# Four modulation tiles in flight instead of two, and the dots spread over eight up rounds, in a hybrid decoder layer on eight cores

### Which function is being tuned?

```
sc = silu(c)
mod = sc @ w_ada[l] + b_ada[l]                    # 1024 -> 9 * 1024
sh1, sc1, gt1, sh2, sc2, gt2, sh3, sc3, gt3 = split(mod, 9)
n1 = modulate(rmsnorm(h, g_ffn1), sh1, sc1)
h = h + 0.5 * gt1 * ((silu(n1 @ w1) * (n1 @ w3)) @ w2)      # F = 2816, all 512 tokens
n = modulate(rmsnorm(h, g_mix), sh2, sc2)
...                                               # two attentions, gates, w_out with gt2
n3 = modulate(rmsnorm(h, g_ffn2), sh3, sc3)
h = h + 0.5 * gt3 * ((silu(n3 @ w1b) * (n3 @ w3b)) @ w2b)
```

### What was edited?

`ada_ring` becomes four tiles of 4 KB per partition. Two lie where the old two lay; the two new ones lie on tiles 20 and 21 of `mid` (`mid_at + 4096 * (KF - 4 + i)` for i = 2, 3), which are also the places of `first_raw[4]` and `first_raw[5]`. There are four semaphores `ada_in` instead of two. GpSimd's queue issues tiles 0 and 1 as before, waits for the last split of the first chunks (`lo_done`, KD) ahead of tile 2, and from tile 4 on waits for the dot t - 4. The 56 dots are put into rounds 2 to 9, seven in each; round 10 has none. In a round two stand at the start, one after `lo1(2i+2)`, two between the products of the first and the second tile with Silu, two at the end.

```
-ADA_UPTO = [ADA_TILES * i // (UP_PAIRS - 2) for i in range(UP_PAIRS - 1)]
-ADA_ROUNDS = [range(0)] * 2 + [range(ADA_UPTO[i], ADA_UPTO[i + 1]) for i in range(UP_PAIRS - 2)]
+ADA_UPTO = [ADA_TILES * i // (UP_PAIRS - 3) for i in range(UP_PAIRS - 2)]
+ADA_ROUNDS = [range(0)] * 2 + [range(ADA_UPTO[i], ADA_UPTO[i + 1]) for i in range(UP_PAIRS - 3)] + [range(0)]
...
-        ada_ring = sb("ada_ring", [P, 2, D])
+        ada_ring = [sb(f"ada_ring{i}", [P, D]) for i in range(2)]
...
         mid = sb("mid", [P, KF, 2, S], F32R)
+        ada_ring += [sb(f"ada_ring{i}", [P, D], at=mid_at + 4096 * (KF - 4 + i)) for i in (2, 3)]
...
-        ada_in = [sem(f"ada_in{r}") for r in range(2)]
+        ada_in = [sem(f"ada_in{r}") for r in range(4)]
...
             for t in range(ADA_TILES):
-                if t >= 2:
-                    pool.wait_ge(ada_sum, t - 1)
-                pool.dma_start(ada_ring[:, t % 2, :], ada_rest[t]).then_inc(ada_in[t % 2], 16)
+                if t >= 4:
+                    pool.wait_ge(ada_sum, t - 3)
+                elif t >= 2:
+                    pool.wait_ge(lo_done, KD)
+                pool.dma_start(ada_ring[t % 4][:], ada_rest[t]).then_inc(ada_in[t % 4], 16)
...
                     for t in tiles:
-                        dve.wait_ge(ada_in[t % 2], 16 * (t // 2 + 1))
+                        dve.wait_ge(ada_in[t % 4], 16 * (t // 4 + 1))
                         at = 2 * KD + t
-                        dot(ada_ring[:, t % 2, :], mod[:, at:at + 1], ada_sum)
+                        dot(ada_ring[t % 4][:], mod[:, at:at + 1], ada_sum)
 
                 ada(ADA_ROUNDS[i][:2])
                 if i >= 2:
                     lo1(2 * i + 2)
-                ada(ADA_ROUNDS[i][2:4])
+                ada(ADA_ROUNDS[i][2:3])
                 for t in range(2):
                     dve.wait_ge(w3_tiles, 2 * i + t + 1)
                     dve.wait_ge(silu_done, 2 * i + t + 1)
                     v.tensor_tensor(nt[:, t, :], nt[:, t, :], ps[:, 4 * (i % 2) + 2 + t, :], ALU.mult).then_inc(mul_done, 1)
+                    if t == 0:
+                        ada(ADA_ROUNDS[i][3:5])
...
-                ada(ADA_ROUNDS[i][4:])
+                ada(ADA_ROUNDS[i][5:])
```

### Where does the old version spend its time?

How to read it: one execution, slowest core, us unless ns; L and a number is a source line. 1 busy time by engine, 2 the same in 40 slices (tenths; PEclk the granted TensorE clock), 3 DMA queues, 4 the chain that set the end, 5 groups by cost and what they waited for, 6 DMA issues and landing times.

```text
span 628.4 us, 8473 instructions; the slowest of 8 cores (618.7 to 628.4 us)
## 1 busy us (share of the span) xinstructions
PE 575.0 (91%) x3123; PEld 456.0 (73%) x3123; DVE 306.8 (49%) x480; ACT 172.3 (27%) x233; POOL 78.3 (12%) x105
## 2 busy tenths in 40 slices
PE   2699999999899699997799999989999999689985
PEld 2688888878687588885688888979778976466621
DVE  3499764656656458556321221587268851311101
ACT  4433533113123032233021212454442432210000
POOL 2000010111111111111000000639620000000000
PEclk9999999999899899999799999989999999989999
DMA  8994566757657576756466563110773599999995
GB/s 231 334 336 173 135 199 184 204 181 241 234 169 252 193 253 210 275 185 234 187 195 207 170 213 96 57 69 5 250 283 123 192 305 339 342 339 343 335 327 220
DMA packets 24376, 138.52 MB, mean 220 GB/s; under 512 B 2832, under 2 KB 3088, under 8 KB 12048
## 3 DMA queue, kind: packets, MB, share of 16 engines
q1 hardware_dynamic: 16272, 108.62, 51.9%
q0 software_dynamic: 8064, 29.36, 14.2%
HBM read 137.71 MB, written 0.26 MB: 220 GB/s over the span
## 4 chain that ended last, share of the span: by engine, by line
PE 48%; DMA 29%; DVE 9%; issue 8%; SPq 3%; ACT 2%; DVEq 0%; POOLq 0%; ACTq 0%
DMA ada_ring<-ada_rest 22%; PE ps L1232 9%; PE ps L1046 7%; PE ps L1048 7%; PE ps L1047 7%; DMA ring<-stream 5%; DVE ada_ring L710 5%; SPq L339 3%; PE ps L1102 2%; PE ps L1103 2%; PE ps L1107 2%; PE ps L1187 2%; PE ps L1188 2%; PE ps L1189 2%; DMA h<-xT 2%
## 5 line engine op out<-in xcount | busy, mean ns | idle before, releaser
L1046 PE MATMUL ps<-n_hi,w_hi 128*128 128x512 f32 x312 | 123.4, 395 | 9.1 <-DVE w_lo L750 9.1
L1047 PE MATMUL ps<-n_lo,w_hi 128*128 128x512 f32 x312 | 122.8, 394 | 0.0
L1048 PE MATMUL ps<-n_hi,w_lo 128*128 128x512 f32 x296 | 116.2, 392 | 0.0
L750 DVE TENSOR_TENSOR w_lo<-raw,w_hi 128x2048 fp32r<-128x2048 f32 x29 | 66.4, 2290 | 88.6 <-ACT w_hi L503 88.6
L710 DVE SCALAR_TENSOR_TENSOR ada_ring<-ada_ring,sc 128x1024 f32<-128x1024 f32 x56 | 67.7, 1223 | 72.1 <-DMA ada_ring<-ada_rest 71.6
L1046 PE MATMUL ps<-mid,w_hi 128*128 128x512 f32 (+1 forms) x208 | 75.2, 362 | 7.1 <-DVE w_lo L750 7.1
L503 ACT ACTIVATE w_hi<-raw 128x2048 fp32r<-128x2048 f32 x29 | 55.4, 1912 | 84.5 <-PE ps L1048 84.2
L1046 PEld LDWEIGHTS ps<-n_hi,w_hi 128*128 128x128 f32 x312 | 59.2, 190 | 23.8 <-issue 11.4
L1047 PE MATMUL ps<-mid,w_hi 128*128 128x512 f32 (+1 forms) x208 | 74.8, 359 | 0.0
L1048 PE MATMUL ps<-mid,w_lo 128*128 128x512 f32 (+1 forms) x208 | 74.6, 359 | 0.0
L1047 PEld LDWEIGHTS ps<-n_lo,w_hi 128*128 128x128 f32 x312 | 59.4, 191 | 12.1
(11 more groups left out here) (246 smaller groups left out, 733.3 us busy)
## 6 DMA issues: line engine op xcount, KB each, us to landing
ring<-stream SPq DMA_DIRECT2D x59, 1024.0 KB, 17.5
ada_ring<-ada_rest POOLq DMA_DIRECT2D x56, 512.0 KB, 5.3
raw<-up SPq DMA_DIRECT2D x18, 1024.0 KB, 6.5
raw<-down SPq DMA_DIRECT2D x11, 1024.0 KB, 5.3
slab<-ada_head SPq DMA_DIRECT2D x8, 1024.0 KB, 22.4
first_raw<-first_up SPq DMA_DIRECT2D x8, 512.0 KB, 19.8
h<-xT SPq DMA_DIRECT2D x4, 512.0 KB, 11.1
ring<-xw SPq DMA_DIRECT2D x1, 800.0 KB, 8.2
```

The lines of the kernel that those rows point to most:

```text
L750: v.tensor_tensor(w_lo[u % 2][:], raw[u % 2][:], w_hi[u % 2][:].bitcast(F32), ALU.subtract).then_inc(lo_done, 1)
L1046: pe.matmul(dst, whi, xhi, start=first, stop=False, skip_group_check=True)
L1047: pe.matmul(dst, whi, xlo, start=False, stop=False, skip_group_check=True)
L1048: return pe.matmul(dst, wlo, xhi, start=False, stop=last, skip_group_check=True)
```

### What were the times without the change?

| what | us |
|---|---|
| median of 3 runs (lowest, highest) | 629.11 (628.85, 678.81) |
| the profiled execution's own time | 629.97 |
| its slowest core (5), span | 628.4 |
| its other cores, spans | 618.7 to 626.2 |
| busy TensorE / VectorE / ScalarE / GpSimd, core 5 | 575.0 / 306.8 / 172.3 / 78.3 |
| TensorE waiting for `w_lo` (L1046 on L750), core 5 | 16.2 in 6 waits |
| VectorE waiting for modulation tiles (L710), core 5 | 71.6 in 23 waits |

### Faster or slower?

New time over old: 0.9694, so faster.

Over the executions beside each other, the changed kernel took 607.39 us in the median (606.99 to 613.42) against 628.98 for the kernel before: ratio 0.9694, 95% interval [0.9655, 0.9733]. Three more rounds on another chip gave 0.9665 [0.9647, 0.9683]. The forecast was 609 us, in a range of 603 to 617. Both ratios leave out slow executions, more than 1.5% above the fastest with some cores at a lower clock: 678.81 us of the kernel before on the first chip, and on the second 641.39 of the kernel before (one of seven) and 618.1, 618.5 and 632.9 of the changed kernel (three of six).

The account below looks back on a forecast made before the run. TensorE was held up by waits for `w_lo` behind late tiles. Core 5 would gain 23.0 us to 605.4, but core 3, gaining 17.4, would be slowest at 607.4; plus 1.6 gives 609 us, range 603 to 617.

Parts of the forecast that it names:

- What bounds it: Up stage: TensorE waits 16.2 us for `w_lo`, because VectorE's split stands behind dots waiting for tiles requested only two dots earlier.
- The gain on core 5, 23.0 us: Up stage of core 5: 21.35 us of excess over the stall-free matmul pace, plus 1.7 us for the clock after 301.93.
- the ideal way: First `mm3` matmul to the norm without stalls, summed from matmul counts and paces: 313.6 us.
- Part 1: Four buffers in the up stage: requests at least 9.2 us old at use, so all tile waits go at zero cost.
- the slack of 5.5 to 6: Microseconds by which VectorE's low-part splits in an up-stage round may be late before TensorE waits for them.
- rival (b): Up stage: tiles landing late in bursts leave part of the gain unrealised; 616 to 620 us, range 612 to 622, chance 0.12.
- Traffic: Up-stage rounds need 5.8 MB in 21.8 us, 265 GB/s, against a capacity taken as 339 to 343.
- Part 2: Seven dots in each of rounds 2 to 9: no delay; emptying round 10 removes a 5.79 us stall, already in the 23.0.
- Part 3: GpSimd's new wait ahead of tile 2 costs zero: the last first split ends at 66.7, its first issue is at 67.45.
- The slowest core: Each core gets its own gain; core 3, gaining 17.4 us, becomes slowest at 607.4, plus 1.6 gives 609 us.
- rival (e): Unbroken TensorE work on all cores is granted a lower clock, 0.90 in the mean over 312 us: 642 us, chance 0.02.
- The tail shifts as a block: The tail from about 503 us on starts by TensorE's releases, so it moves earlier with the norm.

Follow-up runs that it names:

- E7: The kernel before (two buffers, old places of the dots) with its dots in eight rounds of seven, none in round 10; ratio 1.0188 to the kernel before.
- E1: The changed kernel (four buffers, eight rounds) with the dots at their old places; way 313.6 us, median 631.0 us on a chip granting 0.81 over long stretches.
- E4: The changed kernel without the loads of tiles 4 to 55, so its output is wrong; way 313.5 to 313.6 us, profiled execution 613.44 us.
- E3: The changed kernel with three buffers instead of four; way 313.6 us at full clock, median 631.0 us on a chip granting 0.81 over long stretches.
- E5: The changed kernel with all seven dots of a round ahead of its W1 split; 609.7 us in the median, ratio 0.9682 to the kernel before.
- E6: The changed kernel with a second, unread 512 KB load beside each of tiles 4 to 39; ratio 1.0168 to the kernel before.
- E2: The changed kernel's rounds and places of the dots on the old two buffers; median 657.3 us beside 652.9 of the kernel before.
- the last batch: Four buffers in old places, three buffers, two buffers in new places, rerun at 0.81 clock: 664.2, 663.3, 677.5 us; kernel before 665.9.

### Why was the prediction right, point by point?

- **What bounds it: right.** The stalls were tile waits behind which the split stood, and the deeper ring alone takes them away (E7 against E1). E4 shows that removing the loads altogether gives the same up stage.
- **The gain on core 5, 23.0 us: measured 23.0,** idle and clock together, from 336.6 to 313.6 us of way, and the sum of 313.6 us for the ideal way holds on every core at full clock. The start of the norm moved by 24.1 us (405.0 to 380.9); 1.1 of them are an earlier first matmul, of which the prediction says nothing. The stretches at 1.2 GHz behind the stalls went with them, as forecast: 1.00 from 68 to 385.
- **Part 1, the age of requests: right in mechanism and size.** The landing was taken as 8 with 13 as the upper bound and measured as 7.9 in the median and 12.6 at most; tile waits are 1.0 us where under 10 were forecast; the slack of 5.5 to 6 held up in E3 (waits of up to 5.9 us without effect) and E5. The sign by which I "would be wrong", a dot between the products that waits, did show, by up to 1.3 us; it was no sign against the account, as the second product waits for TensorE anyway. The 4.6 us that rival (b) would put on a tile requested during four dots did not come: GpSimd's issue took 0.527 us in minimum and median and 0.776 at most, before and after. That sentence had stretched its source: the Trainium skill ("SBUF — State Buffer", "Who interferes with whom") names copies, casts and `tensor_scalar` as the instructions that can take the wider modes, and a dot is none of them.
- **Traffic: the need right, the capacity a little high.** 265 GB/s forecast, 263 measured. I took 339 to 343 as the capacity from the end of the kernel; E6 measured 330.
- **Part 2, the order costs nothing: right with four buffers, but not priced apart.** I didn't say that the eight rounds are a cost of their own. E7 gives it: 1.9% with two buffers. Only the ring hides it.
- **Part 3, the new wait: right.** GpSimd's wait for the last first split is invisible: its first issue is at 66.8 us on core 5, and that split ends at 66.0.
- **The slowest core: the step that missed.** I carried each core's first matmul and its time behind the norm over and named core 3, at 607.4. Its way came out as summed, 313.6, but its first matmul started at 67.7 us instead of the 70.7 of the trace of before: 3.0 us of the 607.4 belong to that one execution. In the three executions that show no sign of the 0.81 clock (mean clocks of 0.965 and more) the slowest cores were 4, 1 and 1 at 605.4 to 606.1, and which it is changes from one execution to the next. These three left no trace; in the profiled one such differences go with a stretch at 1.2 GHz behind the norm (6.8 us on core 0 at 395) or a longer one at 525 (10.2 us on core 0, 6.8 on the others). In those three the maximum over eight such draws was 1.3 to 2 us below my figure; that is the distance from 609 to 607.4. Both parts of core 3's figure are chance values of one execution, so it is in part luck that 609 lies within 2 us of the median.
- **The clock, rival (e), was given 0.02 and its evidence was too narrow.** The row of full clock on busy cores was of one execution on one chip. The runs have a third granted value, 0.81, for tens or hundreds of microseconds: in the tail of the profiled execution, and through most of the last batch. What it did was not what the rival said, though. It came to the kernel before as well, and it doesn't take the gain by slowing the changed kernel more; the longer round hides most of the stalls that the gain consists of (shown on two buffers in E2, inferred for the kernel before). The Trainium skill ("TensorE: Matmul & The Clock Gate", "Part 1: The HAM clock gate") has a limiter that holds a die at 13/16 of the clock when several of its cores run dense matmuls; 0.81 is that value. By its rule all eight cores should show it in the up stage, and the traces agree only in part: all eight cores are at 1.00 there in the profiled execution, two of the eight show 0.81 in each of E1, E2 and E3, and all do in the last batch.
- **The tail shifts as a block: right.** From the norm to the end core 5 needed 223.4 us before; by core it was 219 to 223 before and is 219 to 224 in the changed kernel's second trace, which has no 0.81 (norm at 381 to 383, ends at 600 to 606.5).

No variant has a shorter up stage than the changed kernel: three buffers and the old places have the same way of 313.6 us (their totals have no changed kernel beside them), and seven first is level with it in the total or a little above (609.7 against 608.0 to 608.8 us), since TensorE is already never idle in the stage.

### What carries over to other kernels?

A wait on an engine that is off the critical path costs nothing until it pushes something that the critical engine wants past its slack; so find the hand-over (here `lo1`), work out by how much it may be late, and count how many waits stand ahead of it in program order. For a ring of buffers compare the age of a request at its use, in dots and other work, with the landing under the new load (here 9.2 us against 7.9 in the median and 12.6 at most, with the slack for the difference), and the bytes of a round with what the DMA engines give when full. Moving the consumers about, without deeper buffering, gained nothing here, and squeezing them into fewer rounds cost 2%. Compare such variants by a way between two landmarks of one core, both inside the stage, on cores with the same clock: in the variants without stalls it repeats here within 0.1 us, while the start of the norm alone varies by 4 us.

### What did the runs show of the hardware?

A granted clock of 0.81 on pairs of cores or on all, where a 512-column matmul of this kernel takes 0.262 us from start to start against 0.226 to 0.227 at 1.00: 16% longer for 19% less clock. The 0.81 came to two cores of a die for 160 us while its other cores kept 1.00 (E1 to E3). The 16 DMA engines of a core are full at 330 GB/s in the mean of 140 us with 512 KB and 1 MB loads on two queues at once (E6), while 337 to 348 GB/s were seen from 507 to 525 us in the changed kernel with 1 MB loads on one queue. The landing of a 512 KB tile grew with the load: 5.3 us in the median with two in flight, 7.9 with four, 11.9 in E6. Issuing a 512 KB load beside running VectorE dots took GpSimd 0.53 us whether two or four were in flight (29.8 us for 56 before and after).
